# The seam between two mixers reordered, and first output products placed inside the last attention head and the last SSM group

**Profiler page.** How to read it: one execution, slowest core, us unless ns; L and a number is a source line. 1 busy time by engine, 2 the same in 40 slices (tenths; PEclk the granted TensorE clock), 3 DMA queues, 4 the chain that set the end, 5 groups by cost and what they waited for, 6 DMA issues and landing times.

```text
span 1525.8 us, 23386 instructions
## 1 busy us (share of the span) xinstructions
PE 1400.5 (92%) x8440; PEld 1230.7 (81%) x8440; DVE 937.5 (61%) x1664; ACT 770.7 (51%) x1568; POOL 382.1 (25%) x324
## 2 busy tenths in 40 slices
PE   4999999999999999789995899999999999996897
PEld 4888898898889889668874698988989888885675
DVE  4596656566556665635106567888778788776222
ACT  4332456455556645633216455665756566564231
POOL 0000021121111112112233242424334242333233
PEclk9999999999999999989997999999999999995899
DMA  9253112111211112134411111211211111110631
GB/s 368 73 183 139 42 63 94 52 52 52 89 61 56 52 53 77 52 134 143 147 35 69 44 57 41 69 55 55 67 43 69 41 59 51 55 69 1 216 129 55
DMA packets 37956, 124.40 MB, mean 82 GB/s; under 512 B 5392, under 2 KB 5648, under 8 KB 37904
## 3 DMA queue, kind: packets, MB, share of 16 engines
q1 hardware_dynamic: 33296, 113.21, 21.3%
q10 hardware_dynamic: 4608, 10.49, 2.1%
HBM read 109.00 MB, written 14.68 MB: 81 GB/s over the span
## 4 chain that ended last, share of the span: by engine, by line
PE 54%; DVE 14%; issue 10%; POOL 9%; ACT 9%; DMA 3%; SPq 1%; DVEq 0%; POOLq 0%; ACTq 0%
PE psL L1808 13%; PE psC L1808 5%; PE psL L2109 4%; PE psS L1793 4%; POOL xw L1771 3%; PE psS L1795 3%; PE psS L1794 3%; DMA Y1raw<-y_spill 2%; PE psT L1954 2%; POOL Hlo L1777 2%; PE psV L1793 2%; PE psV L1795 2%; PE psV L1794 2%; POOL Hlo L1778 2%; PE psL L1793 2%
## 5 line engine op out<-in xcount | busy, mean ns | idle before, releaser
L1655 POOL TENSOR_TENSOR wlo<-wraw,whi 128x1024 fp32r<-128x1024 f32 x64 | 153.1, 2391 | 511.5 <-ACT whi L597 412.9
L1808 PE MATMUL psL<-hhi,whi 128*128 128x512 f32 x304 | 124.2, 409 | 0.0
L1808 PE MATMUL psL<-hlo,whi 128*128 128x512 f32 x304 | 123.0, 405 | 0.0
L1808 PE MATMUL psL<-hhi,wlo 128*128 128x512 f32 x304 | 121.3, 399 | 0.0
L2109 PE MATMUL psL<-h1hi,whi 128*128 128x512 f32 x256 | 103.2, 403 | 0.0
L2109 PE MATMUL psL<-h1hi,wlo 128*128 128x512 f32 x256 | 101.6, 397 | 0.0
L2109 PE MATMUL psL<-h1lo,whi 128*128 128x512 f32 x256 | 101.2, 395 | 0.0
L1262 DVE TENSOR_REDUCE smax<-psS 128x1 f32<-128x256 f32 (+3 forms) x96 | 68.0, 708 | 51.9 <-PE psS L1795 51.9
L1293 DVE TENSOR_TENSOR PTlo<-psT,PThi 128x256 fp32r<-128x256 f32 (+3 forms) x96 | 68.1, 710 | 49.0 <-ACT PThi L740 47.8
L1771 POOL TENSOR_TENSOR xw<-xt,GP 128x256 f32<-128x256 f32 x80 | 67.3, 867 | 92.4 <-DVE GP L1524 51.7
L597 ACT ACTIVATE whi<-wraw 128x1024 fp32r<-128x1024 f32 x54 | 56.6, 1051 | 64.5 <-PE psV L1795 64.5
(11 more groups left out here) (415 smaller groups left out, 4564.0 us busy)
## 6 DMA issues: line engine op xcount, KB each, us to landing
wraw<-in_w_ssm SPq DMA_DIRECT2D x48, 512.0 KB, 3.2
wraw<-in_w_in SPq DMA_DIRECT2D x40, 512.0 KB, 3.9
wraw<-in_w_out SPq DMA_DIRECT2D x32, 512.0 KB, 3.8
ada<-in_w_ada SPq DMA_DIRECT2D x16, 512.0 KB, 14.4
wraw<-in_w_ada_late SPq DMA_DIRECT2D x16, 512.0 KB, 4.5
X<-in_xc SPq DMA_DIRECT2D x12, 512.0 KB, 9.8
y_spill<-Yst SPq DMA_DIRECT2D x16, 384.0 KB, 2.5
X<-y_spill ACTq DMA_DIRECT2D x16, 384.0 KB, 3.2
```

The lines of the kernel that those rows point to most:

```text
L1655: G_.tensor_tensor(wlo[:, par], wraw[:, slot], f(whi[:, par]), ALU.subtract).then_inc(s_weight_lo, 1)
L1808: last = PE_.matmul(out, a, b, start=i == 0 and not shared, stop=i == 3 * KT - 1, skip_group_check=True)
```

**Old kernel.**

- time, median of 3 runs: 1528.34 us (1525.8 to 1529.1)
- profiled execution's own time: 1527.73 us
- span of the profile: 1525.8 us
- PE busy: 1400.5 us (92%)
- DVE busy: 937.5 us (61%)
- ACT busy: 770.7 us (51%)
- POOL busy: 382.1 us (25%)

**Reference program.**

```python
h = rms_norm(x, norm_pre[l]) * (1.0 + sc[:, None, :]) + sh[:, None, :]
hc = rms_norm(ctx, norm_pre[l]) * (1.0 + scc) + shc
...
x = x + gt[:, None, :] * rms_norm(y, norm_post[l])
if need_ctx:
    ctx = ctx + gtc * rms_norm(yc, norm_post[l])
...
z, xbc, dt = split_cols(u @ w_in, SSM_SPLITS)          # the SSM layer's input projection
xbc = jax.nn.silu(dwconv_centered(xbc, conv_w, conv_b))
dt = jax.nn.softplus(dt.astype(jnp.float32).reshape(bsz, L, 2, SSM_HEADS) + dt_bias.astype(jnp.float32))
```

**Change tried.** Three places change. (1) At the seam the two context tiles are normalised as a batch of their own, and context tokens are transposed, scaled, split and projected (dt, the first two tiles) ahead of the latent ones; the latent columns k are then handled one by one with dt's and the first tile's products between them. dt's running sums come after all four tiles of the first group. dt's weights have their own split buffers, made during the last output tiles. (2) In the last attention head's last four slots PE computes the first four heads' output products into three of the six banks; what these need is reloaded and split from the head's start on. (3) In the last SSM group PE computes the first four output products into three of the four banks, at two state steps and two chunks.

```diff
+        XNc = sbuf(s, "XNc", [P, CT, D_MODEL])
+        dthi = sbuf(s, "dthi", [P, KT, 2 * SSM_HEADS], f32r)
+        dtlo = sbuf(s, "dtlo", [P, KT, 2 * SSM_HEADS], f32r)
+        HSc = Yo[:, 0:2, :].rearrange("p t d -> p (t d)").rearrange("p (k c) -> p k c", k=KT)
+        HSl = Yo[:, 2, :].rearrange("p (a b) -> p a b", a=2)
...
     with ExitStack() as s:
-        XN = sbuf(s, "XN", [P, TT, D_MODEL])
-        HS1 = sbuf(s, "HS1", [P, 2, TOK])
-
+        first_columns = sbuf(s, "first_columns", [P, 8, 256])
+        XNl = sbuf(s, "XNl", [P, LT, D_MODEL])
+
+    def xn(t):
+
+        return XNc[:, t, :] if t < CT else XNl[:, t - CT, :]
...
+    FILL0 = 4
...
+    def h1_ctx_bank(k):
+
+        return (psT[:, 0:512], psT[:, 512:1024], psL[0], psL[1])[k // 2][:, CTX * (k % 2):CTX * (k % 2 + 1)]
+
+    def h1_lat_bank(k):
+
+        return (psS, psT)[k // 2 % 2][:, 512 * (k % 2):512 * (k % 2 + 1)]
...
-    NORM_BATCHES = ((0, 4), (4, TT))
+    NORM_BATCHES = ((0, CT), (CT, TT))
+    NORM_BETWEEN = 4
+
+    FILL1 = 4
...
+        def y_load(k):
+            if k >= 2:
+                act.wait_ge(s_y_lo, k - 1)
+            act.wait_ge(s_y_stored, 16 * (k + 1) + STORED)
+            act.dma_start(Yraw[:, k % 2, :], io["y_spill"][k]).then_inc(s_y_loaded[k % 2], 16)
+
+        def y_hi(k):
+
+            act.wait_ge(s_y_loaded[k % 2], 16 * (k // 2 + 1))
+            A_.activation(Yhi[:, k, :], Yraw[:, k % 2, :], ACT.Copy).then_inc(s_y_hi, 1)
+            if 1 <= k < HEADS - 1:
+                y_load(k + 1)
+
+        LAST = (GROUPS - 1) * BLOCKS
...
+                if last and s == LAST:
+                    act.wait_ge(s_g_lat_proj, GROUPS + HEADS)
+                    y_load(0)
+                    y_load(1)
+                if last and LAST < s <= LAST + FILL0:
+                    y_hi(s - LAST - 1)
...
-            A_.activation(psT[:, :], X1[:, t, :], ACT.Square, accum_out=ssq[:, 0, t:t + 1]).then_inc(s_sum_of_squares, 1)
+            A_.activation(xn(t), X1[:, t, :], ACT.Square, accum_out=ssq[:, 0, t:t + 1]).then_inc(s_sum_of_squares, 1)
+
+        def x_normed(t):
+
+            act.wait_ge(s_rstd, TT if t < CT else TT + 3)
+            A_.activation(xn(t), X1[:, t, :], ACT.Copy, scale=rstd[:, 2, t:t + 1]).then_inc(s_x_normed, 1)
...
-                        act.wait_ge(s_y_loaded[k % 2], 16 * (k // 2 + 1))
-                        A_.activation(Yhi[:, k, :], Yraw[:, k % 2, :], ACT.Copy).then_inc(s_y_hi, 1)
-                        if 1 <= k < HEADS - 1:
-                            y_load(k + 1)
+                        if k >= FILL0:
+                            y_hi(k)
...
+                if nh == 1 and t == TT - 1:
+                    x_normed(1)
                 if nh == 1 and t >= 2:
                     x_squares(t - 2)
-
-
-        x_squares(TT - 2)
-        act.wait_ge(s_out_half, 2 * TT)
-        for b, (t0, t1) in enumerate(NORM_BATCHES):
-            act.wait_ge(s_rstd, TT + 2 + b)
-            for t in range(t0, t1):
-                A_.activation(XN[:, t, :], X1[:, t, :], ACT.Copy, scale=rstd[:, 2, t:t + 1]).then_inc(s_x_normed, 1)
-            if b == 0:
-                x_squares(TT - 1)
+                if nh == 1 and t == 2:
+                    act.wait_ge(s_raw_weights_loaded[NR - 1], 16 * (USES_SSM[NR - 1] + 1))
+                    A_.activation(dthi[:], wraw[:, NR - 1, :, 0:2 * SSM_HEADS], ACT.Copy).then_inc(s_weight_hi, 1)
+                if nh == 1 and t == TT - 2:
+                    x_normed(0)
+
...
+        def h1_ctx(half):
+
+            act.wait_ge(s_x_transposed, KT + half + 1)
+            for k in range(half * KT // 2, (half + 1) * KT // 2):
+                last = A_.activation(HSc[:, k, :], h1_ctx_bank(k), ACT.Identity, bias=mod[:, ADA + k, 1:2],
+                                     scale=gain[:, 1, k, 1:2])
+            last.then_inc(s_h_scaled, 1)
+
+        def h1_lat(k):
+
+            act.wait_ge(s_x_transposed, KT + 2 + k + 1)
+            if k >= 2:
+                act.wait_ge(s_h_lo, KT + 2 + k - 1)
+            A_.activation(HSl[:, k % 2, :], h1_lat_bank(k), ACT.Identity, bias=mod[:, ADA + k, 0:1],
+                          scale=gain[:, 1, k, 0:1]).then_inc(s_h_scaled, 1)
+
+        act.wait_ge(s_gain_columns, KT + 1)
+        h1_ctx(0)
+        x_squares(TT - 2)
+        h1_ctx(1)
+        x_squares(TT - 1)
+        act.wait_ge(s_out_half, 2 * TT)
         ssm_hi(0, 0, 1)
-        act.wait_ge(s_gain_columns, KT + 1)
+        ssm_hi(0, 1, 0)
+        for t in range(CT, TT):
+            x_normed(t)
+        act.wait_ge(s_rows_loaded, 16)
+        A_.activation(rows1[:, 0:H2_], rows1[:, 0:H2_], ACT.Exp).then_inc(s_rows_loaded, 1)
+        act.wait_ge(s_halved_columns, 3)
+        conv_ctx(0, 0, psC)
...
         for k in range(KT):
-            act.wait_ge(s_x_transposed, KT + k + 1)
-            if k >= 2:
-                act.wait_ge(s_h_lo, KT + k - 1)
-            ps = (psS, psT)[k % 2]
-            A_.activation(HS1[:, k % 2, 0:CTX], ps[:, 0:CTX], ACT.Identity, bias=mod[:, ADA + k, 1:2],
-                          scale=gain[:, 1, k, 1:2])
-            A_.activation(HS1[:, k % 2, CTX:TOK], ps[:, CTX:TOK], ACT.Identity, bias=mod[:, ADA + k, 0:1],
-                          scale=gain[:, 1, k, 0:1]).then_inc(s_h_scaled, 1)
-
-
+            h1_lat(k)
+            if k == KT // 2 - 1:
+                conv_ctx(0, 1, psV[:, CTX:2 * CTX])
         act.wait_ge(s_dt_projected, 1)
-        A_.activation(CTH[0:H2_, 0:CTX], psC[0:H2_, 0:CTX], ACT.Copy)
-        A_.activation(CTH[0:H2_, CTX:TOK], psL[0][0:H2_, :], ACT.Copy).then_inc(s_dt_evacuated, 1)
-        ssm_hi(0, 1, 0)
+        act.wait_ge(s_x_transposed, KT + 2 + KT)
+        act.wait_ge(s_conv_ctx, 2)
+        A_.activation(CTH[0:H2_, 0:CTX], psV[0:H2_, 0:CTX], ACT.Copy)
+        A_.activation(CTH[0:H2_, CTX:TOK], psL[1][0:H2_, :], ACT.Copy).then_inc(s_dt_evacuated, 1)
+        conv_lat(0, 0)
+        ssm_hi(0, 2, 1)
         act.wait_ge(s_dt_step, 2)
         A_.activation(dt_e, dt_nx, ACT.Exp).then_inc(s_dt_step, 1)
         act.wait_ge(s_dt_step, 4)
         A_.activation(dt_l, dt_u, ACT.Ln).then_inc(s_dt_step, 1)
...
+        conv_lat(0, 1)
+        ssm_hi(1, 0, 0)
+        conv_ctx(0, 2)
         act.wait_ge(s_a_split, 1)
         A_.activation(ahi[:], dt_a, ACT.Copy).then_inc(s_a_split, 1)
-        act.wait_ge(s_halved_columns, 3)
-        conv_ctx(0, 0)
         A_.activation(dt_u, dt_u, ACT.Ln).then_inc(s_dt_step, 1)
+        conv_tanh(0, 0, first=True)
+        conv_lat(0, 2)
+        ssm_hi(1, 1, 1)
+        conv_tanh(0, 1)
         act.wait_ge(s_running_sums, 1)
...
                     ssm_hi(2 * g + 3, 1, 1)
+                if last and c == 0:
+                    y1_hi(3)
...
-                        if 1 <= k < HEADS - 1:
-                            y1_load(k + 1)
+                        if k >= FILL1:
+                            y1_hi(k)
...
+                if last and LAST + 1 < s <= LAST + 1 + FILL0:
+                    y_lo(s - LAST - 2)
...
         out_first_half(0, Yo)
+        V_.scalar_tensor_tensor(gain[:, 1], mod[:, ADA + KT:ADA + 2 * KT, :], 1.0, bcast2(col("pre", KT, KT), KT),
+                                ALU.add, ALU.mult).then_inc(s_gain_columns, 1)
+        gate_columns(1)
         dve.wait_ge(s_gate_rows_out, 2)
         dve.wait_ge(s_x_reloaded, 16 * TT)
         out_variance(0, 0)
         for t in range(TT):
+            if t == NORM_BETWEEN - 1:
+                norm_variance(*NORM_BATCHES[0])
             out_scaled(0, t, Yo, grow[:, int(t < CT), :])
             if t < TT - 1:
                 out_variance(0, t + 1)
-            else:
-                norm_variance(*NORM_BATCHES[0])
+            if t == 1:
+                dve.wait_ge(s_weight_hi, W_DT + 1)
+                dve.wait_ge(s_weight_lo, W_DT)
+                V_.tensor_tensor(dtlo[:], wraw[:, NR - 1, :, 0:2 * SSM_HEADS], f(dthi[:]), ALU.subtract).then_inc(s_weight_lo, 1)
             out_added(0, t, X1, Yo)
-
...
+        def h1_ctx_split(half):
+
+            k = slice(half * KT // 2, (half + 1) * KT // 2)
+            dve.wait_ge(s_h_scaled, KT + half + 1)
+            V_.tensor_copy(h1hi[:, k, 0:CTX], HSc[:, k, :]).then_inc(s_h_hi, 1)
+            dve.wait_ge(s_h_hi, KT + half + 1)
+            V_.tensor_tensor(h1lo[:, k, 0:CTX], HSc[:, k, :], f(h1hi[:, k, 0:CTX]), ALU.subtract).then_inc(s_h_lo, 1)
+
+        def h1_lat_split(k):
+
+            dve.wait_ge(s_h_scaled, KT + 2 + k + 1)
+            V_.tensor_copy(h1hi[:, k, CTX:TOK], HSl[:, k % 2, :]).then_inc(s_h_hi, 1)
+            dve.wait_ge(s_h_hi, KT + 2 + k + 1)
+            V_.tensor_tensor(h1lo[:, k, CTX:TOK], HSl[:, k % 2, :], f(h1hi[:, k, CTX:TOK]), ALU.subtract).then_inc(s_h_lo, 1)
...
-        dve.wait_ge(s_rows_loaded, 16)
+        h1_ctx_split(0)
+        norm_variance(*NORM_BATCHES[1])
+        h1_ctx_split(1)
+        ssm_weight_lo(W_SSM, 1, 0)
+        dve.wait_ge(s_halved_columns, 2)
+        group_taps(0)
+        for k in range(KT):
```

(249 more changed lines are left out.)

110 lines of the change are left out of this document (18 added, 92 removed).

**Outcome.** Faster: a run takes 2.5% less time than it did.

The changed kernel takes 1490.12 us (median of 4 runs, 1489.44 to 1491.1) against 1528.23 us: ratio 0.9754, 95% interval 0.9737 to 0.9771. It is faster by 38 us, more than the 28 us forecast and inside the range of 1487 to 1514 us. Its profiled execution took 1491.1 us, with a span of 1489.4 us.

A forecast was written before the change was run, and what follows sets the result against it. The prediction took PE, busy 92% of the span, to bound the kernel. Savings of 14 us at the seam, 6 in the last head and 8 in the last group sum to 28 us, so 1500 us, between 1487 and 1514.

The forecast's parts named there:

- The path and the sign: Whole kernel: PE bounds it, almost no PE work is removed, work moves into gaps at three places; faster 0.93, slower 0.04.
- The seam: Seam: context work fills the 15.9 us wait, the 4.0 us wait vanishes; 14 us saved after 2 to 4 given back.
- The last head: Last attention head: 36 matmuls, 8 us, move into its gaps; added splits take some back; 6 us saved.
- The last group: Last SSM group: 36 matmuls, 8 us, moved, 4.6 us Y1parts wait gone, less earlier weights and four DVE splits; 8 us saved.
- The term left without a figure: Half-clock stretches: steady filling saves "a little more" behind the head, column-by-column work removes "some half-clock time" in the seam; no size.
- The way to end slower: Last head and group: splits and reloads stall ACT and DVE; late running sums hold up group 0; about 1535 us, slower 0.04.

**Why the prediction was right, and which terms were off.**

The main cause of the 38 us is that PE, the engine that bounds the kernel, has fewer and shorter waits at three places and runs at a higher clock there. Cut at equal marks, the last head gives 8.2 us, the seam between the two mixers 15.8 us and the last SSM group 10.0 us; 21.6 us of these 34.0 are idle time that went, 12.4 us are the same matmuls taking less time, some 11.5 us of it by the clock. Another 2.4 us of the shorter span lie in stages that no part of the change touches, and the last 1.7 us are between the profiled executions and the medians. So of the 10 us by which the forecast of 28 us fell short, 6 us belong to the three places, about 2 us to each, and 4 us to nothing that was changed: later medians of the kernel before itself were 1525.18 and 1527.29 us instead of 1528.23 us.

- **The path and the sign were right.** The forecast said that PE bounds the kernel, that its work would not shrink, and that work would move into gaps at three places. The looped groups between them stayed at 462 us.

- **The seam: the sum was nearly right (14 us forecast, 15.8 measured), its parts were not.** The forecast counted some 8 us of context work filling the 15.9 us wait; with the context held back until all six tiles were normalised the seam took 86.84 us instead of 76.17, so it is worth 10.7 us. The forecast let the latent tiles become ready no earlier, perhaps 2 us later; their norm ended 15.6 us after the seam's start, and 15.9 us in the kernel before. The forecast counted the move of dt's running sums behind four tiles at the 4.0 us that the old order waited, less 2 to 4 us given back at group 0. With the sums put back ahead of the tiles the seam took 87.3 us, so the move is worth 11.1 us: PE then waits 13.2 us until dt, the step sizes, is split for its running sums. The 4.0 us was a price of the old order, in which one tile's products stood between dt and its sums; the change takes that tile away to do it with dt. With both moves undone the changed seam takes 97.9 us, 6.0 us more than the kernel before. The forecast did not see this new wait, nor that the late sums cancel it. The amount given back, 3.4 us of waits for group 0's tokens where the kernel with the sums first has 0.9, is as forecast.

- **The last head: 6 us forecast, 8.2 measured.** The mechanism held: the first heads' output products moved into the head's gaps. These 36 matmuls, which follow each other every 0.234 us in a full stretch, are 8.4 us; when they were computed in the gaps and then again in the main loop, 6.7 us came back. The forecast let the added splits take some of it back; with these alone, and no product in the gaps, the stage took 79.3 us against 79.4 us before, so no such price shows. The busy gaps' clock, 0.98 instead of 0.91, added 1.4 us, no more than the 1.3 us by which this stage differed between two kernels with the same code in it.

- **The last group: 8 us forecast, 10.0 measured, with the terms in other sizes.** The forecast had 8 us for 36 moved matmuls and the end of a 4.6 us wait for the split parts of what the output product reads, less a price for weight tiles due earlier and for four splits in DVE's chain. The wait's term came in first: with that input reloaded from DRAM and split early, and no product moved, the stage fell from 86.5 to 81.2 us. Its second part, with the output product, became 7.6 us shorter, and PE's waits for these parts fell from 7.2 to 1.5 us there; its first part became 2.4 us longer (0.9 us longer than in the kernel that changes the seam alone), which holds the price of the splits if there was one. The moved products were worth only 4.7 us more: 2.7 us when they were computed in the gaps and thrown away, and the last 2.0 us, to 76.5, when they were not computed again. With them gone from behind the group, the output product reaches the reload's pace and waits four times for the parts, 6.9 us in all. So the wait that the forecast let disappear came back in other places.

- **The term left without a figure is the clock.** The forecast gave it "a little more" in the head and "some half-clock time" in the seam, and no figure. PE's busy time fell by 3.1, 3.1 and 6.2 us in the three stages at a count of matmuls equal to within two. The clock's part of that, estimated from the time that PE was busy at half clock, is some 3.4, 2.1 and 5.9 us. In the last group's first part the granted clock rose from 0.64 to 0.85 of 2.4 GHz, a mean of the levels 2.4 and 1.2 GHz. That being busy itself brings this is shown by the kernel that computes 72 matmuls only to throw them away: with the same useful work it ends its two stages 4.1 us sooner than the one that leaves the gaps empty, and its four runs, at mean clocks of 0.981 to 0.985 against 0.970 to 0.974, all end before the other's, by 5.9 us in the medians. The Trainium skill says in "Perfetto Trace Analysis", section "Matmul Optimizations": "The matmul engine dynamically scales power based on utilization, so it's important that matmuls execute back-to-back in batches." The runs here agree, with those 5.9 us.

- **The way to end slower did not come.** The forecast's way to about 1535 us was that early splits and reloads stall the serial chains and that the late running sums hold up the first SSM group. The early splits did not lengthen the head (79.3 against 79.4 us), and the late sums cost group 0 only 2.5 us of waits, while the wait they replace is 13.2 us.

Of the seam's 3.1 us of busy time, 1.9 us went with the context's lead and the late sums: PE was busy 67.5 us there before, 66.3 us with these two undone, and 64.4 us in the changed kernel. What stays open is how sure the last group's smaller pieces are: in one kernel with the same code there, the group's first part took 49.29 us at a clock of 0.78 instead of 45.98 us at 0.85, and a piece of 2.0 or 2.7 us from single executions is no larger than that.

**What to carry to other kernels.**

Price a move in the order that it leaves behind, not in the old one: a wait of 4 us can be the rest of a longer chain that some other work was covering, and whoever takes that work away needs a new cover. Where PE waits in many short stretches, count its busy time at equal matmuls as well as its idle time, for the clock can be a third of the gain, as it was here. And behind a fill, look for the next bound: in the last group it was the reload of what the product reads, and 5.3 of the 10.0 us came from starting that earlier.

**What was not expected of the hardware.**

Work whose result is thrown away paid for itself: 72 extra matmuls, 16.8 us at 0.234 us each, made the kernel faster than leaving the gaps empty (1499.95 against 1505.84 us, four runs each without overlap), with the clock of the last group's first part at 0.85 instead of 0.62. And the clock of a stretch is not fixed by the stretch's own code: with the same instructions there, that part had 0.85 in the changed kernel and 0.78 in one whose seam alone was different.
